# Up-projection by seven products: a new order of products, operands prepared in the block ahead, gating that lags

### What is the reference?

```python
def rmsnorm(x, g):
    xf = x.astype(jnp.float32)
    y = xf * lax.rsqrt(jnp.mean(xf * xf, axis=-1, keepdims=True) + EPS)
    return (y * g.astype(jnp.float32)).astype(x.dtype)

def conv_ffn(x, buf, w_up, conv_w, conv_b, w_down):
    t = x.shape[1]
    u = x @ w_up
    ext = jnp.concatenate([buf.astype(u.dtype), u], axis=1)
    c = conv_b
    for k in range(CONV_W):
        c = c + ext[:, k:k + t] * conv_w[k]
    gate, val = jnp.split(c, 2, axis=-1)
    h = jax.nn.gelu(gate, approximate=True) * val
    return h @ w_down, ext[:, -(CONV_W - 1):]
...
    x = x + rmsnorm(concat(A, B) @ w_out, g_attn_post)
    x = x + rmsnorm(conv_ffn(rmsnorm(x, g_ffn_pre)), g_ffn_post)
```

### What was edited?

The order of the seven products becomes B11, T2, T3, T1, T4, B21, B22. The last product but one is accumulated in PSUM on the first one (before, the last was), the banks rotate over three blocks, and VectorE mixes in five steps instead of six. T3 is made from the place of T2 instead of from B22. The residual and normalisation of block 3 join those of block 4 in the late work, two tiles in a block of the up-projection. In the last block of the output projection VectorE and ScalarE instead prepare the operands of the first products. At the change of groups the operands come first, and the conv and gating of the last block come after them, catching up over the next blocks with a second place for the sums. Two tiles of output weights are loaded before the attention output and x.

```diff
-        B11, T2, T3, T4, T1, B22, B21 = range(PRODUCTS)
+        B11, T2, T3, T1, T4, B21, B22 = range(PRODUCTS)
...
+        def sums_of(q):
+            return u_other if q >= KF and q % 2 == 0 else u_first
+        def slots_of(q):
+            return ((2, 1, 3, 0), (3, 1, 0, 2), (0, 1, 2, 3))[q % 3]
...
-        LATE_NORM = (0, KD + 2)
+        LATE_NORM = (0, 6, 12)
+        LATE_ROOT = (5, 10, 15)
...
     # SyncE
-            sp.dma_start(eps_col[:], d["eps"]).then_inc(const_in, 16)
-            sp.dma_start(gains[:], d["gains"]).then_inc(const_in, 16)
...
+            load_out(4)
+            load_out(5)
+            load_a(1)
+            sp.dma_start(eps_col[:], d["eps"]).then_inc(const_in, 16)
+            sp.dma_start(gains[:], d["gains"]).then_inc(const_in, 16)
             load_x(0)
-            load_a(1)
-            for c in range(4, KD):
+            for c in range(6, KD):
                 load_out(c)
...
     # TensorE, a block of the up-projection
-                first, spare = (3, 0) if p else (0, 3)
-                slots = (first, 1, 2, spare, 1, 2, first)
+                first, left, second, right = slots_of(q)
+                slots = (first, left, second, right, left, first, right)
...
-                    if i == 0:
-                        pe.wait_ge(evacuated, OC) if q == 0 else pe.wait_ge(mixed, 6 * q - 3)
+                    if i == 0 and q:
+                        pe.wait_ge(mixed, 5 * q - 3)
...
-                                               start=(k == 0 and m == 0 and i < 6), stop=(k == KH - 1 and m == 2),
+                                               start=(k == 0 and m == 0 and i < 5), stop=(k == KH - 1 and m == 2),
...
     # VectorE
                 elif i == T3:
-                    dve.wait_ge(xr_in[4], right)
-                    dve.tensor_tensor(x_raw[T3], x_raw[B22], x_raw[T3], ALU.subtract).then_inc(t_made, 1)
+                    dve.wait_ge(xr_in[2], right)
+                    dve.tensor_tensor(x_raw[T3], x_raw[T2], x_raw[T3], ALU.subtract).then_inc(t_made, 1)
...
-            normed(LAST - 1, 6)
-            normed(LAST - 1, 7)
             x_sums(0, T1)
+            x_sums(0, T3)
+            sums(0, 0)
+            sums(0, 1)
+            x_sums(0, T2)
             x_low(0, B11)
-            x_sums(0, T2)
+            up_weights(0, 0)
+            up_weights(0, 1)
             x_sums(0, T4)
-            x_low(0, T2)
-            x_sums(0, T3)
+            for i in (T2, T3, T1, T4):
+                x_low(0, i)
...
+            def change_of_groups(q):
+                for i in (T2,):
+                    x_low(1, i)
+                mix_upper_right(q - 1)
+                x_low(1, T3)
+                x_low(1, T1)
+                mix_first(q)
+                x_low(1, T4)
+                mix_second(q)
+                x_low(1, B21)
+                mix_lower_right(q)
+                x_low(1, B22)
+                mix_lower_left(q)
+                conv(q - 1, 1)
+                conv(q - 1, 0)
+                glu(q - 1)
...
+            for q in range(KF):
+                next_quad(q)
+            x_low(1, B11)
+            x_sums(1, T3)
+            x_sums(1, T2)
+            x_sums(1, T4)
+            change_of_groups(KF)
+            for q in range(KF + 1, QUADS):
+                next_quad(q)
```

More of the change, by code:

```diff
@@ L2065, in mix_and_ffn @@
         sq_down = [tiles_of(2 * TB, 2, TB, room), tiles_of(19072, 2, TB)]
+        LATE = [(c, j) for c in (LAST - 1, LAST) for j in range(KD)]
         squares = {}
@@ L2069, in mix_and_ffn @@
                 squares["out", b, j] = len(squares)
-                for t in (2 * j - 2, 2 * j - 1) if b and 1 <= j <= 4 else ():
+                for t in (2 * j - 2, 2 * j - 1) if 0 < b < LAST and 1 <= j <= 4 else ():
                     squares["res", b - 1, t] = len(squares)
-        for j in range(KD):
-            squares["res", LAST, j] = len(squares)
+        for c, j in LATE:
+            squares["res", c, j] = len(squares)
         for b in range(BLOCKS):
@@ L2213, in _, with keep_yo @@
                 keep_xn(b - 1, 0)
+            def keep_yo(b):
+                n = cols(b)[1]
+                sp.wait_ge(evacuated, KD * (b + 1))
+                for part in range(2):
+                    of = slice(KH * part, KH * (part + 1))
+                    sp.dma_start(d["yo_scr"][b - LAST + 1][:, of, 0:n], yo[b % 2][:, of, 0:n]).then_inc(yo_out, 16)
             sp.wait_ge(chunk_done, KD * LAST)
+            load_left(0, B11, 0, 0)
             keep_xn(LAST - 2, 1)
-            load_left(0, B11, 0, 0)
+            sp.wait_ge(xn_out[0], 64)
+            load_right(0, T3, 1, 0)
+            load_right(0, T2, 2, 1)
             sp.wait_ge(chunk_done, KD * LAST + 2)
@@ L2227, in _ @@
             sp.wait_ge(chunk_done, KD * LAST + 7)
-            load_right(0, B22, 4, 1)
-            keep_xn(LAST - 1, 0)
+            load_left(0, B21, 5, 1)
             sp.wait_ge(chunk_done, OC)
-            load_left(0, B21, 5, 1)
             for x in (A21, A22, A11, A12):
                 load_weights(1, x)
[L2234 to L2238, removed]
@@ L2280, in _ @@
                     load_down(0)
[L2281 to L2284, removed]
+                for t in late_x1(q):
+                    late_first(t)
+                for t in late_xn(q):
+                    late_second(t)
                 sp.wait_ge(chunk_done, product(q, 0))
@@ L2310, in _ @@
                     load_down(1)
-                if q >= 1:
+                if 1 <= q < KF:
                     keep_h(q - 1)
                 sp.wait_ge(chunk_done, product(q, 3))
+                if last:
+                    load_h(0, 5)
+                sp.wait_ge(chunk_done, product(q, 4))
                 if nxt:
@@ L2317, in _ @@
                     load_left(1, T4, 3, 1)
-                if last:
-                    sp.wait_ge(chunk_done, product(q, 4))
-                    load_h(0, 5)
+                if q > KF + 2:
+                    keep_h(q - 1)
+                sp.wait_ge(chunk_done, product(q, 5))
+                if nxt:
+                    load_weights(q + 2, A12)
+                if turn:
+                    load_left(1, B21, 5, 1)
                 if q + 1 in (KEPT, KEPT + 1):
                     keep_weights(q + 1)
[L2323 to L2326, removed]
+                for t in late_x1(q):
+                    late_first_out(t)
+                for t in late_xn(q):
+                    late_second_out(t)
+                sp.wait_ge(chunk_done, product(q, 6))
                 if turn:
-                    sp.wait_ge(chunk_done, product(q, 5))
                     load_right(1, B22, 4, 1)
[L2330 to L2333, removed]
+                if q + 2 == BACK[0]:
                     fetch_weights(q + 2, 1)
-                if turn:
-                    load_left(1, B21, 5, 1)
+                if q + 2 == BACK[1]:
+                    fetch_weights(q + 2, 0)
+                    fetch_weights(q + 2, 1)
+                if KF <= q <= KF + 2:
+                    keep_h(q - 1)
             def load_x1(b):
@@ L2639, in _ @@
                         invert(2 * b - 2, cols(b - 1)[1])
[L2640 removed]
+                    if 0 < b < LAST and j == 6:
                         invert(2 * b - 1, cols(b - 1)[1])
[L2642 removed]
+                    for t in (2 * j - 2, 2 * j - 1) if 0 < b < LAST and 1 <= j <= 4 else ():
                         res_square(b - 1, t)
@@ L2645, in _ @@
                         att(b + 1, k)
-                    if b == LAST and j == 5:
+                    if b == LAST and j == 2:
+                        x_round(0, B11)
+                    if b == LAST and j == 3:
                         up_weights(0, 0)
                         up_weights(0, 1)
+                    if b == LAST and j == 4:
+                        x_round(0, T2)
+                    if b == LAST and j == 5:
+                        x_round(0, T3)
                     if b == LAST and j == 6:
-                        x_round(0, B11)
+                        x_round(0, T1)
+                        x_round(0, T4)
             def corner_out(q):
-                s, first = divmod(q, KF)[0], 3 if q % 2 else 0
-                act.wait_ge(chunk_done, product(q, 6))
+                s, u, first = q // KF, sums_of(q), slots_of(q)[0]
+                act.wait_ge(chunk_done, product(q, 5))
                 if q:
-                    act.wait_ge(conv_part, 4 * q)
+                    act.wait_ge(conv_part, sums_free(q))
                 for bank, of, to in corner(s):
@@ L2711, in _, with late_square, chain_then_first @@
-            for q in range(QUADS):
-                s = q // KF
+            def late_square(t):
+                c, j = LATE[t]
+                n = cols(c)[1]
+                act.wait_ge(x1_made, KD * c + j + 1)
+                act.activation(late_y[t % 2][:, 0:n], late_x[t % 2][:, 0:n], ACT.Square).then_inc(sq_made, 1)
+            def chain_then_first(q):
                 if q:
```

(152 more changed lines are left out.)

289 lines of the change are left out of this document (141 added, 148 removed).

### What did one profiled run look like?

One profiled execution on the slowest core, in us unless ns is written; L12 is line 12 of the kernel. 1 busy time (PEld: TensorE's weight loads), 2 busy tenths in 40 slices (PEclk: granted clock), 3 DMA queues, 4 the chain that ended last, 5 costly groups with the idle time before them and its releaser, 6 DMA issues.

```text
span 2661.2 us, 42677 instructions
## 1 busy us (share of the span) xinstructions
PE 2550.3 (96%) x15719; PEld 2354.6 (88%) x15719; DVE 1957.8 (74%) x2585; ACT 1284.9 (48%) x2475; POOL 469.6 (18%) x367
## 2 busy tenths in 40 slices
PE   8999978899999998988999999799999999999997
PEld 7999955677777878988999999799999999999997
DVE  6877668788878854999888886888888754465454
ACT  5444258567666764445444433444444444344242
POOL 1111041244334433440000000000000011111111
PEclk9999989899999999999999999899999999999999
DMA  7666656444444524564432335322222354645633
GB/s 217 224 225 219 199 177 181 101 82 83 81 77 78 96 75 161 182 215 167 171 109 87 101 99 183 127 78 83 73 81 78 117 206 163 233 167 186 232 132 120
DMA packets 222657, 376.89 MB, mean 142 GB/s; under 512 B 56692, under 2 KB 159828, under 8 KB 220628
## 3 DMA queue, kind: packets, MB, share of 16 engines
q1 hardware_dynamic: 222452, 374.23, 45.6%
HBM read 269.37 MB, written 105.57 MB: 141 GB/s over the span
## 4 chain that ended last, share of the span: by engine, by line
PE 72%; DVE 6%; ACT 2%; issue 2%; POOL 2%; SPq 1%; DMA 1%; DVEq 0%; ACTq 0%; POOLq 0%
PE mf_ps L2496 32%; PE mf_ps L2519 17%; PE at_ps L1643 7%; PE mf_ps L2435 5%; PE at_ps L1629 2%; PE at_ps L1661 2%; PE at_ps L1664 2%; PE at_ps L1662 2%; DVE la_part L1743 1%; POOL mf_area L2397 1%; ACT wa_prob L1142 1%; DVE la_low L1441 1%; DMA room<-in_w_out 0%; DVE mf_rounded L2908 0%; ACT mf_rounded L2765 0%
## 5 line engine op out<-in xcount | busy, mean ns | idle before, releaser
L2496 PE MATMUL mf_ps<-mf_rounded,mix_rest_rounded 128*128 128x264 f32 x4752 | 676.5, 285 | 10.5 <-DVE mf_rounded L2908 10.5
L2496 PEld LDWEIGHTS mf_ps<-mf_rounded,mix_rest_rounded 128*128 128x128 f32 x4752 | 621.8, 189 | 11.6 <-issue 8.3
L2519 PE MATMUL mf_ps<-mf_rounded,mix_rest_rounded 128*128 128x424 f32 (+1 forms) x2616 | 504.9, 354 | 0.0
L2519 PEld LDWEIGHTS mf_ps<-mf_rounded,mix_rest_rounded 128*128 128x128 f32 x2616 | 490.6, 188 | 12.3 <-issue 1.3
L3023 DVE TENSOR_TENSOR mix_rest_rounded<-mf_area,mix_rest_rounded 128x1408 fp32r<-128x1408 f32 x80 | 129.9, 1623 | 247.2 <-ACT mix_rest_rounded L2750 247.2
L2496 PE MATMUL mf_ps<-mf_rounded,mf_rounded 128*128 128x264 f32 x1584 | 284.4, 288 | 8.0 <-DVE mf_rounded L2908 4.2
L1643 PE MATMUL at_ps<-ahead_q,ahead_k 96*128 96x512 f32 (+8 forms) x1008 | 259.3, 366 | 0.0
L2750 ACT ACTIVATE mix_rest_rounded<-mf_area 128x1408 fp32r<-128x1408 f32 x80 | 110.5, 1381 | 306.6 <-PE mf_ps L2519 304.1
L1700 ACT ACTIVATE la_prob<-at_ps 128x512 f32<-128x512 f32 (+1 forms) x336 | 175.5, 522 | 155.9 <-PE at_ps L1643 140.1
L2397 POOL TENSOR_TENSOR mf_area<-mf_area 128x424 f32<-128x424 f32 (+1 forms) x97 | 155.6, 1604 | 507.0 <-ACT mf_area L2553 367.5
L2496 PEld LDWEIGHTS mf_ps<-mf_rounded,mf_rounded 128*128 128x128 f32 x1584 | 232.8, 192 | 9.0 <-issue 8.6
(11 more groups left out here) (248 smaller groups left out, 4639.8 us busy)
## 6 DMA issues: line engine op xcount, KB each, us to landing
mf_area<-in_w_down SPq DMA_DIRECT2D x80, 704.0 KB, 4.1
mix_rest<-in_w_up SPq DMA_DIRECT2D x168, 256.0 KB, 3.0
pi_w_raw<-in_w_in SPq DMA_DIRECT2D x49, 512.0 KB, 6.3
h_scr<-mf_area SPq DMA_DIRECT2D x22, 528.0 KB, 3.5
h_scr<-mf_area SPq DMA_DIRECT2D x22, 496.0 KB, 3.3
mf_area<-h_scr SPq DMA_DIRECT2D x8, 1060.0 KB, 6.6
la_rec_all<-inv_scr SPq DMA_DIRECT2D x32, 256.0 KB
ahead_k<-kn_scr SPq DMA_DIRECT2D x28, 280.0 KB, 5.1
```

What stands on the lines that cost most here:

```text
L2496: mm = pe.matmul(pair[slots[i]][:, e], w[:, k], x[:, e * HB:(e + 1) * HB], start=(k == 0 and m == 0 and i < 6), stop=(k == KH - 1 and m == 2),
L2519: mm = pe.matmul(acc[:, t % 2, 0:n], w[:, half, k], x(b, kk)[:, 0:n], start=(kk == 0 and e == 0), stop=(kk == KF - 1 and e == 2))
```

### How long did it take before?

| what | value |
|---|---|
| median of 3 runs | 2662.8 us |
| the profiled execution's own time | 2663.3 us |
| its span | 2661.2 us |
| granted TensorE clock, mean | 0.981 |
| TensorE busy | 2550.3 us (96%) |
| VectorE busy | 1957.8 us (74%) |
| ScalarE busy | 1284.9 us (48%) |
| up-projection matmuls (L2496), first and last start | 1195.0 and 2133.0 us |
| chain that ended last: L2496, output projection L2435 | 32%, 5% of the span |

### What happened to the run time?

The kernel now needs 1.1% less time.

The changed kernel takes 2632.55 us (median of four runs, 2631.79 to 2633.64), beside 2663.24 us (median of four, 2661.63 to 2665.82) of the kernel before: a ratio of 0.9886, with an interval of 0.9871 to 0.9900, or 30.7 us less. The forecast was 2623 us, in a range of 2608 to 2642.

A forecast was written before the change was run, and what follows sets the result against it. TensorE was taken to bound the up-projection, with gains only in three holes: 21 + 16 + 6 = 43 us, less 3 us kept back for new short waits, giving 2623 us in a range of 2608 to 2642.

The forecast's parts named there:

- The first block of group one, 21 us forecast: Up-projection: with block 3's residual and normalisation moved later, operands are ready before the first product; 21 of 23 us back.
- The change of groups, 16 us forecast: First block of group two: third operand no longer needs the last load, conv and gating wait; 16 of 21 us back.
- the size of the first stall: Change of groups: VectorE prepares later operands beside the first products; a first stall of 2 us was expected.
- The load order, 6 us forecast: Output projection: first late weights come some 8 us earlier, the seventh chunk then waits behind two large loads; 6 us counted.
- VectorE is busy 336 of 400 us, so this fits.: Up-projection blocks: one mixing operation saved per block, late residuals add two rather than one; VectorE was said to have room.
- the way to a slower kernel that I had named: Late work delays a mixing step: 1 us stall in each of 44 blocks costs 44 us, leaving 2667; slower 0.03.
- What the sum kept back: Whole kernel: 3 us held back from the 43 us sum for new short waits.

### Why was the prediction right in the total and where its terms missed?

The change makes the kernel 30.7 us faster, and its main cause is that VectorE prepares the operands of the up-projection one block earlier, free of the residual and normalisation of block 3. The first sum of operands starts 19.4 us into the last block of the output projection instead of 44.2 us, the 9.44 us hole before the first product is gone, and the first block of group one takes 22.3 us instead of 44.8. With 30.8 us of work whose result nobody reads put into VectorE's queue ahead of the first sum, the kernel took 2653.33 us, 20.4 us more than a kernel with the same schedule on the same chip, and the last block of the output projection and the first of group one took 83.7 us together, against 82.8 before the change and 64.5 after it. That is 18.3 of the 30.7 us; the other gains are the change of groups (10.6 us) and the order of loads (6 us), and 8.1 us were lost again in the other blocks of group one. The 3.9 us ahead of the output projection, told at the end of this part, stay open.

- **The first block of group one, 21 us forecast.** The step was that sums and low parts are ready before the first product once VectorE's queue is free, and it held. The block gave 22.5 us, but the last block of the output projection took 4.2 us more, so it was 18.3 us in all. I had left out that ScalarE takes on roundings there and stands 7.2 us in front of them with a finished chunk in PSUM. With the roundings one step later that stall was gone, but the wait came back before the second and fifth product, and the kernel took 2634.6 us: VectorE's chain sets the pace from the moment the load for its first sum has landed.
- **The change of groups, 16 us forecast.** It gave 10.6 us. The direction was right, the size of the first stall was not: I said 2 us, it measured 6.43 us. The term that was mis-sized is the start of the first sum: it waits for a load of 1.1 MB (128x2112 values of four bytes) behind two others of the same size, with the DMA engines busy all the time at 360 to 403 GB/s, and from its start to the second product pass 13.3 us, with two low parts and three more sums in VectorE's queue. With one of those loads moved behind it the sum came 2.9 us earlier, the stall measured 4.57 us and the stage 27.5 us instead of 30.7. Leaving out 2.1 MB of transfer issued just ahead of the three loads changed nothing (2632.9 us, stall 6.43 us). What of the 10.6 us came from the third operand's new source and what from the later conv and gating was not run apart.
- **The load order, 6 us forecast.** The step was that the first late weights come earlier and the seventh chunk waits instead. Block 0 of the output projection became 6.1 us shorter, with a wait of 3.5 us ahead of the seventh chunk; the 10.85 us hole went. The new order of loads alone, in the kernel before, made 2654.7 us out of 2660.75.
- **"VectorE is busy 336 of 400 us, so this fits."** This step failed. Seven of the eight blocks with two late residuals are followed by a stall in front of the next block's third product, 4.3 us together; one more of 0.54 us follows the first block, which has no late residuals, and the 21 blocks took 8.1 us more. This was the way to a slower kernel that I had named, a mixing step behind the product that needs its bank, in 8 of 44 blocks instead of all. The share of busy time said nothing on it: the last mixing step stood in VectorE's queue behind a conv that waited for ScalarE, and ScalarE made two squares first. With ScalarE's conv step (the tap) ahead of the squares the 21 blocks took 4.7 us less and the kernel 2628.77 us, against 2632.9 of a kernel with the changed kernel's schedule on the same chip.
- **What the sum kept back.** I held 3 us back for new short waits; those in block 4 and in the blocks of group one alone cost 12.3 us (some 0.5 us of it is a statistics product that now falls into these blocks). That, with 5.4 us less at the change of groups, is what separates 2632.55 from 2623 us, against 3.9 us that the trace shows ahead of all changed code and 1.5 us more at the first block. These 3.9 us were in no step of the forecast, so that the total came that much closer to it by luck; without them it would be some 2636.5 us, still in the range.

The granted clock adds to the long holes, not to the short ones: over the 439.5 us of group one with its eight stalls of 0.4 to 1.5 us it was 1.00, over the first block of group two 0.83. In the changed kernel it was 0.50, the lower level of 1.2 GHz, for the 5.2 us behind the 6.43 us stall, in which one product of 24 matmuls ran that takes 2.9 us at the full 2.4 GHz:

```profile
1651.80:1657.00 5.20, 5.11 (x23) 5.14 (x24) 5.20 (x9) 5.20 (x11) 0.00 (x0) 0.50 0.93 392
```

The Trainium skill, in TensorE: Matmul & The Clock Gate, "Part 1: The HAM clock gate", says that the gate passes half of the pulses after the engine has been idle and all of them once it has been busy again; the trace agrees, with 0.50 behind that stall and 1.00 in the first block of group one, which had no long hole.

The 3.9 us ahead of the output projection are no effect of the changed part that I could show: nothing is changed there, the runs of the kernel before spread over 2661.63 to 2665.82 us, and the other kernels of this study entered that stage between 977 and 981 us. The kernel before with the new order of loads alone entered it at 979.3 us as well, yet its median fell by only 6.05 us, while its block 0 alone was 6.7 us shorter; that speaks for chance in the one trace of the kernel before. It stays open.

### What carries over to other kernels?

When operands of the next stage can be made while the matrix engine works on the last one, move deferrable vector work out of that stretch before anything else: it was worth 22.5 us here in the block that had waited. New waits on other engines' queues took 12.3 us back, 4.2 in the block before it and 8.1 in the blocks behind it. Deferred work is only free if nothing in an in-order queue waits on it through another engine, so follow each late operation to the step that frees a PSUM bank, rather than adding up busy time. And at a change of phase put the load that the first operation needs as far ahead in the queue as its place allows: 1.1 MB in front of it cost 2.9 us.

### What I had not expected

- A stall taken away in one place came back in another within the same 20 us: block 4 became 5 us shorter and the block behind it 6.5 us longer when ScalarE's roundings were put one step later (37.2 and 28.8 us, against 42.2 and 22.3).
- Idle periods of 0.4 us cost more than themselves: in the changed kernel a block with a 0.44 us stall took 21.3 us (1252.35 to 1273.67), 0.8 us more than the 20.5 us of a block without one. A part of this is how the wait is counted: a matmul is shown for 0.28 us, but the next one starts 0.12 us after it, so the first 0.16 us of a stall lie in the time shown for the last matmul; and the four matmuls behind a stall are shown for 0.75 us, where four take 0.65 elsewhere. The last 0.1 us or so was not tried.
- The place of a load in the one queue decided when it landed: T3's load was issued at 1629.9 us in both kernels, 2.9 us behind T2's in one and ahead of it in the other. The Trainium skill, in DMA: Bandwidth & Descriptors, "Queues, rings and completion order", says that each DMA engine takes the descriptors of a queue's ring in order; the trace agrees, with the sum behind T3's load at 1635.66 us instead of 1638.56 once T2's load stood behind it.
